# Evenly spread projections and value products one tick later in a hybrid decoder block

**Profiler page.** One profiled execution on the slowest core, in us unless ns is written; L12 is line 12 of the kernel. 1 busy time (PEld: TensorE's weight loads), 2 busy tenths in 40 slices (PEclk: granted clock), 3 DMA queues, 4 the chain that ended last, 5 costly groups with the idle time before them and its releaser, 6 DMA issues. The chain is left out here.

```text
span 1691.8 us, 33487 instructions; the slowest of 8 cores (1677.5 to 1691.8 us)
## 1 busy us (share of the span) xinstructions
PE 1447.8 (86%) x10549; PEld 797.6 (47%) x10549; DVE 953.1 (56%) x1821; ACT 938.8 (55%) x1609; POOL 334.7 (20%) x365
## 2 busy tenths in 40 slices
PE   5676778887898878888778796999999999998998
PEld 2333445454454545544445353544455555553443
DVE  3746663545434444445442474448888888883344
ACT  0243655666665666656677374356876666662111
POOL 1111211211212112111130100000054444440000
PEclk9878998999998999989977798999999999999999
DMA  8151211351314312122120665112333333322322
GB/s 135 26 94 26 38 34 32 57 85 30 51 27 79 66 29 48 30 47 52 26 51 2 162 155 120 26 26 84 142 57 57 57 57 57 57 45 81 113 104 108
DMA packets 29814, 108.79 MB, mean 64 GB/s; under 512 B 3432, under 2 KB 3944, under 8 KB 24400
## 3 DMA queue, kind: packets, MB, share of 16 engines
q0 software_dynamic: 19696, 69.72, 24.9%
q1 hardware_dynamic: 9952, 36.95, 6.1%
HBM read 159.60 MB, written 16.78 MB: 104 GB/s over the span
## 5 line engine op out<-in xcount | busy, mean ns | idle before, releaser
L804 ACT ACTIVATE sb_PT<-ps,sb_Bk 128x512 bf16<-128x512 f32 (+3 forms) x640 | 379.2, 661 | 271.0 <-PE ps L545 194.9
L1517 PE MATMUL ps<-at_XT,at_WU 128*128 128x413 bf16 (+1 forms) x1760 | 309.1, 338 | 0.9 <-DVE at_TA L1771 0.9
L1517 PEld LDWEIGHTS ps<-at_XT,at_WU 128*128 128x128 bf16 x1760 | 171.5, 98 | 137.4 <-issue 1.3
L572 PE MATMUL ps<-sb_V,sb_PT 128*128 128x65 bf16 x2368 | 145.2, 200 | 47.4 <-ACT sb_PT L804 32.4
L616 PE MATMUL ps<-sb_WA,at_xb 128*128 128x256 bf16 x1024 | 146.2, 305 | 29.7 <-DVE sb_A L1192 9.5
L1771 DVE SCALAR_TENSOR_TENSOR at_TG<-ps,sb_pp,at_TG 128x411 f32<-128x411 f32 (+1 forms) x220 | 140.9, 640 | 51.4 <-ACT at_TG L1655 51.4
L1418 POOL TENSOR_TENSOR at_H<-at_TG,at_TA 128x411 bf16<-128x411 f32 (+1 forms) x110 | 116.5, 1059 | 252.6 <-ACT at_TG L1663 252.5
L572 PEld LDWEIGHTS ps<-sb_V,sb_PT 128*128 128x128 bf16 x2368 | 112.5, 101 | 100.4 <-issue 82.1
L1449 PE MATMUL ps<-at_WD,at_H 128*128 128x512 bf16 x704 | 153.5, 381 | 4.7 <-POOL at_H L1418 4.7
L1771 DVE SCALAR_TENSOR_TENSOR at_TA<-ps,sb_pp,at_TA 128x411 f32<-128x411 f32 (+1 forms) x220 | 139.8, 636 | 5.3 <-ACT at_TA L1655 5.3
L616 PEld LDWEIGHTS ps<-sb_WA,at_xb 128*128 128x128 bf16 x1024 | 106.5, 108 | 67.0 <-issue 44.9
(11 more groups left out here) (226 smaller groups left out, 2154.1 us busy)
## 6 DMA issues: line engine op xcount, KB each, us to landing
at_xb<-xP POOLq DMA_DIRECT2D x32, 1024.0 KB, 9.5
at_WU<-wslab POOLq DMA_DIRECT2D x68, 256.0 KB, 4.8
at_xin<-xn SPq DMA_DIRECT2D x16, 512.0 KB, 3.8
x2s<-at_X SPq DMA_DIRECT2D x16, 512.0 KB, 2.7
at_xo_in<-x2s SPq DMA_DIRECT2D x16, 512.0 KB, 4.0
out<-at_xo SPq DMA_DIRECT2D x16, 512.0 KB, 2.9
at_WD<-w_down POOLq DMA_DIRECT2D x22, 256.0 KB, 4.2
sb_WB<-winB POOLq DMA_DIRECT2D x4, 1024.0 KB, 15.0
```

Source lines behind the costliest of these rows:

```text
L572: mm = e.matmul(ps[4 + x][:, 65 * q:65 * q + 65], PT[(2 * t + x) % NPT][:, 128 * q - off:128 * q - off + 128], V1[p % 2][:, kt, x, :], sta ...
L804: e.activation(out=PT[no % NPT][:, 0:512 - off], in_=ps[sring.of.get((t, x), 0)][:, 0:512 - off], func=AF.Exp, scale=0.125, bias=Bk[j][:, ...
L1517: mm = e.matmul(ps[k][:, 0:w], WU[n % 4][:, c, :], XT[:, c, 411 * j:411 * j + w], start=(c == 0), stop=(c == NCH - 1))
```

**Timings so far.**

| | before |
|---|---|
| median of 3 runs | 1695.72 us |
| fastest run | 1693.64 us |
| profiled execution: time / span of its slowest core | 1693.92 / 1691.8 us |
| TensorE (PE) busy, share of the span | 1447.8 us, 86% |
| ScalarE (ACT) / VectorE (DVE) busy | 938.8 us, 55% / 953.1 us, 56% |
| mean granted TensorE clock, share of full speed | 0.929 |

**Computes.**

```python
proj = jnp.einsum('bsd,dc->bsc', x, w_in)
fq, fk, fv, ff, hq, hf, hi, hg = jnp.split(proj, splits, axis=-1)
# forgetting attention, causal, c = cumsum(log_sigmoid(ff + b_fox_f))
logits = jnp.einsum('bhqd,bhkd->bhqk', q_blk, k) * scale + c_blk[..., :, None] - c[:, :, None, :]
p = jax.nn.softmax(jnp.where(causal, logits, -jnp.inf), axis=-1)
fox_o = jnp.einsum('bhqk,bhkd->bhqd', p, v)
# HGRN2 in chunks of 64
scores = jnp.einsum('bhtd,bhsd,bhtsd->bhts', qc, kc, decay)
o = einsum('bhts,bhsv->bhtv', scores, vc) + einsum('bhtd,bhdv->bhtv', qc * exp(cum), state)
state = exp(last)[..., None] * state + einsum('bhsd,bhsv->bhdv', k_dec, vc)
hgrn_o = rms_norm(o) * norm_g * silu(hg)
return jnp.einsum('bsc,cd->bsd', concatenate([fox_o, hgrn_o]), w_out)
```

**Change tried.** Three places. Every bundle from the third on gets 20 ticks for its projections, and begins 20 ticks after the one before it; the starts used to be 20, 20, 16 and 24 ticks apart. The first two bundles begin 4 and 3 ticks earlier. In tick t TensorE issues the value products of step t - 1 instead of t. VectorE's normalization and the transposition of the output follow one tick later.

```diff
                 for n in range(16):
                     p, j = n // 4, n % 4
-                    begin = 80 * p + (-32, -12, 8, 24)[j] if n > 1 else (-28, -11)[n]
-                    length = (20, 20, 16, 24)[j] if n > 1 else (17, 17)[n]
+                    begin, length = (20 * n - 36, 20) if n > 1 else ((-32, 17), (-14, 18))[n]
...
-                    t = fill(FIRST[n] + n_steps(n) + 2, 1, "ot", n)
+                    t = fill(FIRST[n] + n_steps(n) + 3, 1, "ot", n)
                     do(t + 1, "ot_d", n)
...
                         if 0 <= t + 1 < len(STEPS):
                             pe_scores(e, t + 1)
                         go(e, phases, t)
-                        if 0 <= t < len(STEPS):
-                            pe_values(e, t)
+                        if 0 <= t - 1 < len(STEPS):
+                            pe_values(e, t - 1)
...
                     for t in TICKS:
-                        if 0 < t <= len(STEPS):
-
-                            n, s = STEPS[t - 1]
+                        if 0 <= t - 2 < len(STEPS):
+
+                            n, s = STEPS[t - 2]
                             if s == n_steps(n) - 1:
                                 dve_norm(e, n)
```

**Effect.** Run time went up by 0.67%.

The changed kernel took 1705.82 us (median of 8 runs, 1702.72 at the fastest) beside 1695.48 us of before: a ratio of 1.0067, 95% interval 1.0046 to 1.0088. It is slower, by 10 to 11 us.

A forecast was written before the change was run, and what follows sets the result against it. The prediction took TensorE to set the mixers' pace without being full, its idle time being what counts. Gains of 20 + 12 + 4 less 9 made 27 us off 1695.7, or 1669 us, range 1640 to 1700.

The forecast's parts named there:

- The wait for the normalized output: TensorE waiting in the mixers for VectorE's normalization: 12.6 us, claimed to stay because values and normalization move together.
- waits for exponentials: TensorE's stands between 80 and 900 us, 29.1 us in 59 pieces: 20 us to go, the rest moving to the scores.
- TensorE's waits for drains: TensorE waiting for VectorE in the mixers, 57.5 us: the even spreading was to give a fifth back, 12 us.
- the seven waits that were listed: TensorE's waits behind drains: sb_Sal 11.3, 8.3 and 7.5, sb_osb 8.0, sb_A 9.5, sb_stb 6.8, sb_oh 6.1 us.
- Fewer stands: TensorE standing less often in the mixers was to keep its clock up, a gain of 4 us.
- an earlier start and a leaner tail: First bundles start with nothing beside them, and the tail without projections grows at clock 0.76: a charge of 9 us.
- The other side: Lean tail and earlier start cost more clock than waits give back, exponential waits move to scores: 1705 us; no separate chance.

**Why the prediction was wrong.**

The prediction was 1669 us, within 1640 to 1700; measured were 1705.82 us, 0.67% slower than before (interval 0.46 to 0.88%). The main cause: the two parts spoil each other. The even spread alone took 1675.05 us (0.9886 of before), the later value products alone 1684.81 us (0.9937), both together 1.0067, where the two ratios would multiply to 0.9824. Of these 2.4%, 1.5 came back when the bundles were moved one tick later as well, so that products and projections stand to each other as with the even spread alone: 1680.16 us (0.9919). In the traces the changed kernel's mixers, behind their first scores, keep TensorE busy 24 us longer than those of the even spread alone (685.86 against 662.01 us, for the same matmuls) and idle 19 us longer (158 against 139). The prediction added the gains of the parts as if neither touched what hides the other's waits; that is the step that failed, in these terms:

- *The wait for the normalized output (12.6 us) was to stay, since values and normalization move together.* This step failed. A bundle's first value products must wait until VectorE has emptied the two banks of the bundle before, six operations that left TensorE standing for 2.17 us at one such place. What can hide them is a projection in the same tick. By the kernels' plans 14 of the 15 changes of bundle had one before, 8 with the even spread alone, and 4 with both parts. Values and normalization moved together, but the projections did not move with them: the wait went to 22.4 us in 12 pieces. It is only part of the loss: with later products alone it is 18.6 us, and that kernel is faster than before.
- *The transposition of the output one tick later* had no place in the sum at all. Put back alone it gave 1692.22 us, about 1% (0.9968 against 1.0067). It shares two banks with the other fills, so its move slid the HGRN2 products of three bundles by a tick, and their state sums then met both value projections instead of one: these three bundles took 130 to 135 us together, and 116 to 120 with the transposition put back. The value projections' wait for the state update, 26.6 us against 7.5 before, is not a measure of it: 22.4 us of it come with the even spread alone, the fastest kernel of all.
- *20 us of the 29.1 us of waits for exponentials were to go.* This step failed. Most of them moved from the value products to the scores, as the prediction described for part of them, and came to 34.3 us with both parts, 49.4 us with later products alone. The gain of later products alone (0.63%) is not in these waits. It is seen in the value products' busy time, 136.2 us against 145.2 at the same 0.20 us each, since 6 of their 320 groups are broken by a wait inside instead of 60.
- *A fifth of TensorE's waits for drains, 12 us, was to come back with the even spread.* The even spread alone gave more, 1.14%, but not by this way alone: the seven waits that were listed fell from 57.5 to 48.2 us, while others appeared, so that all waits for VectorE came to 96.9 us against 99.6. The waits for exponentials fell too, from 29.1 to 23.0 us. Its mixers behind the first scores took 801 us against 838; against that, TensorE's busy time ahead of the first scores grew by 10 us, for two projections that moved there and a lower clock.
- *Fewer stands were to keep the clock up, for 4 us.* That stands and a low clock go together held; the sign did not. TensorE's idle time in the mixers stayed at 158 us, in 198 pieces instead of 288, and so in longer ones, and the clock there fell from 0.90 to 0.86. One projection's 256 matmuls took 81.9 us instead of 68.6. With useless matmuls in the 11 open ticks they took 68.8 us, and the kernel took 1700.40 us, faster than without them.
- *9 us were charged for an earlier start and a leaner tail.* The start was 13 us longer. The last bundle's attention took no longer than before (54 against 55 us from its first scores to its last).
- *The other side*, that the leaner tail and the earlier start cost clock and the waits move to the scores, for 1705 us, gave the right time, and by luck. The waits did move, and the start was 13 us longer; but that start is in the even spread alone too, and the moved waits are in the later products alone, and both were faster than before.

Still open: of the 2.4% the transposition accounts for about 1.0 and the place of the first products for about 0.5 (0.9968 to 0.9919, where 17.6 us less waiting for the normalization came back as 20.8 us more at the scores). The remaining 0.9% is that, on top of the even spread, later products cost 0.3% even in the right place, instead of giving 0.6%. There the waits for exponentials are 45.1 us, against 23.0 with the even spread alone; no run shows whether that is the reason.

**What to carry to other kernels.**

In a hand-made plan, a wait is cheap because of what happens to stand in front of it. Before moving one stream by a tick, list for every wait of the tight engine what fills its tick before and after the move, the products that share its banks included; and time two such moves apart as well as together. Move the streams together where they hide each other's waits. And judge a wait by the kernel's time and not by its length: here the same 22 us of waiting stood in the fastest kernel and in slower ones.

**What was unexpected in the hardware.**

A short stand can be paid twice. In the changed kernel, behind stands of 1.33, 1.40 and 2.17 us, the projection that followed was granted 0.53 to 0.57 of the clock and took 3.19 to 3.46 us instead of 1.9; the idle stretch of 2.17 us itself was still granted 1.00. The length of the stand doesn't decide it: behind one of 1.61 us in the same trace the projection took 1.89 us, and behind one of 1.41 us with the transposition put back 1.91 us. No run shows what does. Even so, some 20 us of useless matmuls in 11 of the stands (an estimate: eight matmuls of 512 columns take 1.90 us, ten of 384 then 1.8 us, 11 times) made the kernel 0.5% faster (1.0067 to 1.0019).
